# Depthwise convolution as plain fp32 matmuls with whole tap matrices, built by VectorE alone

**Profile.** One profiled execution on the slowest core, in us unless ns is written; L12 is line 12 of the kernel. 1 busy time (PEld: TensorE's weight loads), 2 busy tenths in 40 slices (PEclk: granted clock), 3 DMA queues, 4 the chain that ended last, 5 costly groups with the idle time before them and its releaser, 6 DMA issues.

```text
span 1068.6 us, 14714 instructions
## 1 busy us (share of the span) xinstructions
PE 855.6 (80%) x4137; PEld 717.0 (67%) x4138; DVE 642.5 (60%) x772; ACT 402.7 (38%) x524; POOL 419.3 (39%) x384
## 2 busy tenths in 40 slices
PE   0259999899899557999923899999999999989700
PEld 0148888788789555888723688777877787777500
DVE  1885567677675695545457577747454345357448
ACT  2240211102000115444320687747454444457432
POOL 3263023323431684222212366626432433245436
PEclk9959899999898778999955899999999999999955
DMA  8806331332321021121572699989665655574183
GB/s 293 305 3 193 126 112 60 128 93 63 121 79 40 6 87 70 60 74 64 216 279 95 222 357 360 373 317 341 246 223 193 257 219 196 193 286 152 67 346 152
DMA packets 49371, 188.85 MB, mean 177 GB/s; under 512 B 15794, under 2 KB 15922, under 8 KB 32946
## 3 DMA queue, kind: packets, MB, share of 16 engines
q1 hardware_dynamic: 42418, 166.84, 42.9%
q0 software_dynamic: 6912, 21.50, 5.8%
HBM read 171.02 MB, written 20.45 MB: 179 GB/s over the span
## 4 chain that ended last, share of the span: by engine, by line
PE 66%; DVE 11%; issue 7%; POOL 6%; DMA 4%; ACT 3%; SPq 1%; POOLq 1%; ACTq 0%; DVEq 0%
PE ps L1784 5%; PE ps L1786 5%; PE ps L1785 5%; PE ps L1825 4%; PE ps L1980 4%; PE ps L2004 4%; PE ps L1981 3%; PE ps L1985 3%; PE ps L1982 3%; PE ps L1983 3%; PE ps L1984 3%; PE ps L2006 3%; PE ps L2005 3%; PE ps L1875 3%; PE ps L1877 3%
## 5 line engine op out<-in xcount | busy, mean ns | idle before, releaser
L1046 ACT ACTIVATE pr_hi<-raw_gu 128x1024 fp32r (+1 forms) x128 | 132.2, 1057 | 85.1 <-PE ps L1985 53.7
L1478 DVE TENSOR_TENSOR pr_lo<-raw_gu,pr_hi 128x1024 fp32r<-128x1024 f32 x96 | 115.5, 1244 | 64.3 <-ACT pr_hi L1046 63.9
L653 POOL TENSOR_TENSOR mx<-taps_hi,eye 128x640 fp32r<-128x640 f32 x64 | 89.9, 1426 | 121.4 <-PE ps L1827 121.3
L779 POOL TENSOR_TENSOR pr_lo<-raw_gu,pr_hi 128x1024 fp32r<-128x1024 f32 x32 | 78.6, 2457 | 138.0 <-ACT pr_hi L1046 131.3
L1825 PE MATMUL ps<-mx,ut_hi 128*128 128x256 f32 x320 | 92.3, 380 | 25.9 <-DVE ut_lo L1255 17.1
L1784 PE MATMUL ps<-wi_hi,sp_hi 128*128 128x512 f32 x256 | 103.6, 405 | 0.1
L1475 DVE TENSOR_TENSOR pr_lo<-raw_d,pr_hi 128x1024 fp32r<-128x1024 f32 x48 | 64.6, 1378 | 63.9 <-ACT pr_hi L1040 63.9
L1785 PE MATMUL ps<-wi_lo,sp_hi 128*128 128x512 f32 x256 | 101.4, 396 | 0.0
L1786 PE MATMUL ps<-wi_hi,sp_lo 128*128 128x512 f32 x256 | 101.3, 396 | 0.0
L946 ACT ACTIVATE pre<-pre 128x256 f32<-128x256 f32 x32 | 13.3, 417 | 211.5 <-DVE pre L1291 211.5
L1825 PEld LDWEIGHTS ps<-mx,ut_hi 128*128 128x128 f32 x320 | 71.8, 224 | 28.5 <-DVE ut_lo L1255 18.1
(11 more groups left out here) (239 smaller groups left out, 1948.3 us busy)
## 6 DMA issues: line engine op xcount, KB each, us to landing
raw_d<-in_w_down SPq DMA_DIRECT2D x32, 1024.0 KB, 6.9
raw_gu<-in_w_gate SPq DMA_DIRECT2D x32, 1024.0 KB, 5.7
raw_gu<-in_w_up SPq DMA_DIRECT2D x32, 1024.0 KB, 7.0
ada_stage<-in_w_ada SPq DMA_DIRECT2D x64, 256.0 KB, 2.7
stage<-in_w_in SPq DMA_DIRECT2D x8, 1024.0 KB, 5.8
y_all<-y_rows SPq DMA_DIRECT2D x8, 1024.0 KB, 12.1
ada_first<-in_w_ada SPq DMA_DIRECT2D x3, 2048.0 KB, 19.2
xv<-in_x SPq DMA_DIRECT2D x4, 1024.0 KB, 17.9
```

Of the source, the lines that this page charges most:

```text
L1046: act.activation(pr_hi[:, slot_, :].rearrange("p (g n) -> p g n", g=2), raw_gu[:, bass.ds(q, 1), :, k, :].rearrange("p o g n -> p (o g) n" ...
L1478: dve.tensor_tensor(pr_lo[:, slot_, :].rearrange("p (g n) -> p g n", g=2), raw_gu[:, bass.ds(q, 1), :, k, :].rearrange("p o g n -> p (o g) ...
```

**Timings so far.**

| what | value |
|---|---|
| median time, 3 runs | 1070.44 us |
| profiled execution: its own time / its span | 1070.35 us / 1068.6 us |
| PE, PEld, DVE busy | 855.6, 717.0, 642.5 us |
| ACT, POOL busy | 402.7, 419.3 us |
| mean granted TensorE clock | 0.904 |
| line 1825, 128x256 convolution matmul, x320 | 92.3 us busy, mean 380 ns |
| line 1827, 128x128 convolution matmul, x320 | 78.0 us busy, mean 244 ns |
| line 653, Pool's tap matrix half, x64 | 89.9 us busy, mean 1426 ns |
| line 1247, VectorE's tap matrix half, x64 | 78.3 us busy, mean 1267 ns |
| line 1255, `ut_lo`, x16 | 10.6 us busy, mean 680 ns |
| lines 1299 and 1303, moves of the result, x32 each | 13.5 and 13.6 us busy |

**Task.**

```python
def depthwise_conv(u, w, b):                      # 31 taps, one filter per channel
    y = lax.conv_general_dilated(u, w[:, None, :], window_strides=(1,), padding='SAME',
                                 dimension_numbers=('NWC', 'WIO', 'NWC'),
                                 feature_group_count=u.shape[-1])
    return y + b

def conv_module(h, w_in, b_in, w_dw, b_dw, ln_g, ln_b, w_out, b_out):
    a, gt = jnp.split(h @ w_in + b_in, 2, axis=-1)
    u = a * jax.nn.sigmoid(gt)
    u = depthwise_conv(u, w_dw, b_dw)
    u = jax.nn.silu(layernorm(u, ln_g, ln_b))
    return u @ w_out + b_out
```

**Change tried.**

`ut` and `mx` become plain fp32, one copy of each. A tap is one fp32 matmul of 128 columns. There are 10 slots for tap matrices, which VectorE alone builds, spread over the projections from the first quarter on. ScalarE alone writes `ut`. The result of four groups is moved by one add with the bias. Pool no longer builds tap matrices, splits taps or splits output weights; VectorE and ScalarE do all of the output weights' splits, within the last quarter's convolution. The bias loads and the tap loads (two buffers) are issued by SyncE. TensorE's `columns(q)` moves behind the first transposition of the last quarter.

```diff
-MSLOTS = 4
+MSLOTS = 10
...
-        mx = seq("mx", [P, MSLOTS, ND, 2, P], F32R)
+        mx = seq("mx", [P, MSLOTS, ND, P], F32)
...
-            def ut(q, b):
+            def turned(q, b):
+                n = QB * q + b
+                act.wait_ge(ut_tr, ONE + n + 1)
+                if n >= 2:
+                    act.wait_ge(conv_done, ONE + BG * (n - 1))
+                act.activation(ut[:, b % 2, :, PAD:PAD + P],
+                               ps[:, UT[b % 2], :].rearrange("p (g a) -> p g a", g=BG), ACT.Copy).then_inc(ut_done, 1)
...
+            def make_m(n):
+                q, g = n // QG, n % QG
+                if g == 0:
+                    dve.wait_ge(taps_loaded[q % 2], 128 * (q // 2) + 128)
+                if n >= MSLOTS:
+                    dve.wait_ge(conv_done, ONE + n - MSLOTS + 1)
+                dve.tensor_tensor(mx[:, n % MSLOTS, :, :].rearrange("p d (i c) -> p d i c", i=NT),
+                                  taps[:, q % 2, g, :].rearrange("p (d i) -> p d i", d=ND).unsqueeze(3)
                                   .to_broadcast([P, ND, NT, GC]),
                                   eye16[:, :].unsqueeze(1).unsqueeze(1).to_broadcast([P, ND, NT, GC]),
-                                  ALU.mult).then_inc(mlo_done, 1)
+                                  ALU.mult).then_inc(m_done, 1)
...
+            def convolved(q, b):
+                n = QB * q + b
+                vo = xv[:, :, q * CQ + BG * GC * b:q * CQ + BG * GC * (b + 1)].rearrange("p i (g c) -> p g i c", g=BG)
+                dve.wait_ge(bdw_loaded[q % 2], 16 * (q // 2) + 16)
+                dve.wait_ge(conv_done, ONE + BG * (n + 1))
+                dve.tensor_tensor(vo, ps[:, CV[b % 2], :].rearrange("p (g i c) -> p g i c", g=BG, i=NT),
+                                  bdw_row[...]..., ALU.add).then_inc(v_done, 1)
...
             p = NQ - 1                            # VectorE, last quarter
-            first_m(p)
-            ut(p, 0)
-            ut(p, 1)
             column(p)
...
-            for b in range(QB):
-                for h in (2 * b, 2 * b + 1):
-                    convolved(p, h)
-                    if b + 1 < QB:
-                        make_m(p, BG + CG * h)
-                        make_m(p, BG + CG * h + 1)
-                if b < 2:
-                    split_wout(b)
-                if b + 2 < QB:
-                    ut(p, b + 2)
+            for k in range(2):
+                split_wout(k)
+            for n in range(QG * p + 8, QG * p + 10):
+                make_m(n)
+            for k in range(2, 4):
+                split_wout(k)
+            for n in range(QG * p + 10, QG * p + 14):
+                make_m(n)
+            convolved(p, 0)
+            dve.wait_ge(v_done, ONE + 3 * QB)
+            for i in range(NT):
+                quarter_moments(i, 2)
+            for n in range(QG * p + 14, QG * p + 16):
+                make_m(n)
+            convolved(p, 1)
+            split_wout(4)
+            split_wout(5)
+            convolved(p, 2)
+            split_wout(6)
+            split_wout(7)
+            convolved(p, 3)
...
                     for d in range(ND):           # TensorE, one group
-                        tok = slice(2 * PAD - d, 2 * PAD - d + P)
-                        uh, ul = ut_hi[:, b % 2, g, tok], ut_lo[:, b % 2, g, tok]
-                        pe.matmul(o, uh, mx[:, m, d].rearrange("p s n -> p (s n)"), start=(d == 0), stop=False,
-                                  skip_group_check=True)
-                        last = pe.matmul(o[:, 0:P], ul, mx[:, m, d, 0, :], start=False, stop=(d == ND - 1),
-                                         skip_group_check=True)
+                        last = pe.matmul(o, ut[:, b % 2, g, 2 * PAD - d:2 * PAD - d + P], mx[:, m % MSLOTS, d, :],
+                                         start=(d == 0), stop=(d == ND - 1), skip_group_check=True)
                     last.then_inc(conv_done, 1)
...
-            turn(NQ - 1, 0)
+                if q < NQ - 1:
+                    columns(q)
+                else:
+                    turn(q, 0)
+                conv(q - 1, QB - 1, range(CG, BG))
+            columns(NQ - 1)
             turn(NQ - 1, 1)
```

More of the change, by code:

```diff
@@ L40 @@
 CG = 2
-QH = QG // CG
 ND = 5
@@ L111, in dit_layer @@
         stage = seq("stage", [P, 2, 4096 // 2], F32)
-        mx = seq("mx", [P, MSLOTS, ND, 2, P], F32R)
+        mx = seq("mx", [P, MSLOTS, ND, P], F32)
         u = seq("u", [P, 2, QG, NT * GC], F32)
[L114 to L118, removed]
+        ut = seq("ut", [P, 2, BG, P + 2 * PAD], F32)
+        taps = seq("taps", [P, 2, QG, NM], F32)
         bin_row = seq("bin_row", [P, 2 * CQ], F32)
-        bdw_row = seq("bdw_row", [P, CQ], F32)
+        bdw_row = seq("bdw_row", [P, 2, CQ], F32)
         acc = seq("acc", [P, D], F32)
@@ L258, in dit_layer @@
         stage_loaded = [sem(f"stage_loaded{j}") for j in range(2)]
-        taps_loaded = sem("taps_loaded")
+        taps_loaded = [sem(f"taps_loaded{j}") for j in range(2)]
         brow_loaded = sem("brow_loaded")
-        bdw_loaded = sem("bdw_loaded")
+        bdw_loaded = [sem(f"bdw_loaded{j}") for j in range(2)]
         ada_loaded = [sem(f"ada_loaded{j}") for j in range(2)]
@@ L290, in dit_layer @@
         modc_done = sem("modc_done")
-        taps_split = sem("taps_split")
-        mhi_done = sem("mhi_done")
-        mlo_done = sem("mlo_done")
+        m_done = sem("m_done")
         ut_tr = sem("ut_tr")
-        uthi_done = sem("uthi_done")
-        utlo_done = sem("utlo_done")
+        ut_done = sem("ut_done")
         conv_done = sem("conv_done")
-        vb_done = sem("vb_done")
         v_done = sem("v_done")
@@ L437, in load_taps @@
                 for i in range(NT):
-                    sp.dma_start(taps_raw[GC * i:GC * i + GC, :, i + 1:i + 1 + TAPS],
-                                 w_dw[bass.ds(q, 1)].rearrange("q c g t -> (q c) g t")).then_inc(taps_loaded, 16)
+                    sp.dma_start(taps[GC * i:GC * i + GC, q % 2, :, i + 1:i + 1 + TAPS],
+                                 w_dw[bass.ds(q, 1)].rearrange("q c g t -> (q c) g t")).then_inc(taps_loaded[q % 2], 16)
             load_x(0)
@@ L457, in _, with load_bin, load_bdw @@
             sp.dma_start(rb_row[:, :], router_b.rearrange("(b n) -> b n", b=1).partition_broadcast(P)).then_inc(rw_loaded, 16)
-            sp.wait_ge(const_made, 6)
+            def load_bin(q):
+                if q > 0:
+                    sp.wait_ge(pre_done, NT * q)
+                sp.dma_start(bin_row[:, :], b_in[q:q + 1, :].partition_broadcast(P)).then_inc(brow_loaded, 16)
+            def load_bdw(q):
+                if q >= 2:
+                    sp.wait_ge(v_done, ONE + QB * (q - 1))
+                sp.dma_start(bdw_row[:, q % 2, :], b_dw[0:1, q * CQ:q * CQ + CQ].partition_broadcast(P)
+                             ).then_inc(bdw_loaded[q % 2], 16)
+            load_bin(0)
+            load_bdw(0)
+            load_bdw(1)
+            sp.wait_ge(const_made, 5)
             load_taps(0)
+            load_taps(1)
             def load_ada(q, n):
@@ L475, in _ @@
                 for n in range(2 * KT):
-                    if q > 0 and n == 4:
-                        sp.wait_ge(taps_split, 2 * q)
-                        load_taps(q)
+                    if q >= 2 and n == 4:
+                        load_bdw(q)
+                    if 1 <= q < NQ - 1 and n == 12:
+                        sp.wait_ge(m_done, QG * q)
+                        load_taps(q + 1)
                     load_ada(q, n)
+                if q < NQ - 1:
+                    load_bin(q + 1)
             for h in range(2):
@@ L597, in _ @@
         def _(pool):
-            for s_ in (acc_col, acc_done, conv_done, h2_tr, h2t_done, he_done, log_done, mlo_done, modc_done, rt_done, u_done, ut_tr, v_done, y0_done, y1_done):
+            for s_ in (acc_col, acc_done, conv_done, h2_tr, h2t_done, he_done, log_done, modc_done, rt_done, u_done, ut_tr, v_done, y0_done, y1_done):
                 pool.sem_inc(s_, ONE)
@@ L609, in _ @@
             pool.memset(nhalf[:, :], -0.5).then_inc(const_made, 1)
-            pool.memset(taps_raw[:, :, :], 0.0).then_inc(const_made, 1)
-            pool.memset(ut_hi[:, :, :, :].bitcast(F32), 0.0).then_inc(const_made, 1)
-            pool.memset(ut_lo[:, :, :, :].bitcast(F32), 0.0).then_inc(const_made, 1)
+            pool.memset(taps[:, :, :, :], 0.0).then_inc(const_made, 1)
+            pool.memset(ut[:, :, :, :], 0.0).then_inc(const_made, 1)
             pool.wait_ge(pool_chain, 4)
@@ L615, in _ @@
                                pattern=[[-1, P]], channel_multiplier=1).then_inc(const_made, 1)
-            pool.wait_ge(const_made, 6)
+            pool.wait_ge(const_made, 5)
             for b in range(2):
@@ L645, in _ @@
             pool.wait_ge(hlo_done, NT)
[L647 to L693, removed]
             def diagonal(j):
@@ L712, in _ @@
                     diagonal(3)
-                    split_wout(6)
```

(89 more changed lines are left out.)

64 lines of the change are left out of this document (15 added, 49 removed).

**Estimate beforehand.** TensorE bounds the stage while a projection runs beside the convolution; at quarter starts and through the last quarter it waits for operands. Savings of 23, 6.8 and about 4 us, 34 in sum, less 1: 1070.4 - 33 = 1037 us, range 1025 to 1053.

**Outcome.** The kernel now needs 3.5% less time.

The changed kernel takes 1032.92 us in the median (4 runs, 1031.75 to 1034.75), the kernel before 1070.85 us (4 runs, 1069.86 to 1072.83). The ratio is 0.9645, 95% interval 0.9624 to 0.9667: 37.9 us or 3.5% faster. The profiled execution took 1034.75 us, with a span of 1033.0 us.

What follows compares the result with a forecast made beforehand.

Steps and rivals of the forecast that it cites:

- a tap costs TensorE about the same as one plain fp32 matmul: TensorE, convolution: a tap takes about 0.23 to 0.24 us if load and stream overlap, 0 to 3 us more over 320 taps.
- The rival, in which the load is not hidden: TensorE's taps: 0.47 us each, 77 us added, about 1112 us; called unlikely, slower by over 0.2% given 0.05.
- The last quarter: Last quarter's convolution, 350.8 to 397.8 us: takes 24 us, 23 us saved, as TensorE's waiting for operands goes.
- VectorE's list of work: Last quarter's convolution: VectorE needs about 22 us (8 builds 6.4, 8 weight splits at about 1.2, moments and moves 6).
- Pool was taken to be silent: Last quarter's convolution: Pool silent, eight matrices left to build and ten slots, so TensorE needs 19 us.
- The two waits at the other quarters' starts: TensorE at the other quarters' convolution starts: two waits go, giving 17.1 - 10.3 = 6.8 us.
- The splits that no longer stand behind the last move: End of the convolution: splits that stood behind the last move now stand before it, about 4 us more gained.
- The fear that VectorE's builds in the first quarter cost a few microseconds: First quarter: VectorE, now with builds, has about 5 us of work for a tile's 5.4 us, could cost a few.
- the taps' 1 us of loss: TensorE, convolution: slower taps take 1 us off the 34 us gain.

**Why the prediction was right, and where a step was off.**

The main cause of the 37.9 us is that TensorE no longer waits for convolution operands; its own work hardly changed. The gain has three parts, read at the first matmul of the output projection, which starts 39.5 us earlier. Each is the difference of single traces, and is taken as good to about 2 us.

**The barrier at each quarter's start: 16.8 us.** In the kernel before, Pool waited until the whole convolution of a quarter had been moved before it loaded the bias, split the next taps and built, and the next quarter's convolution waited for that. With a build waiting only for the slot that it writes, and the bias load moved behind the first four builds, the kernel before took 1053.3 us in place of the 1071.8 us measured beside it. Its output projection began 16.8 us earlier, and its last projection already 11.3 us earlier, within 0.4 us of the changed kernel's.

**Pool's builds slowed VectorE's: about 8 us, and 5 to 9 us within the last quarter's convolution.** With the barrier gone and Pool's builds shrunk to 16 columns, the output projection began another 7.8 us earlier, 5.1 of them between the last projection and the last tap. The other way round, a Pool multiplication that nobody needs, put beside the builds of the changed kernel with four slots, cost 11.9 us, 8.9 of them in that stretch, and stretched a build from 0.76 to 1.30 us. In the Trainium skill, SBUF — State Buffer, section "SBUF: two separate sides", GpSimd and VectorE share a port pair that one instruction holds from its start to its end while the other waits, and a VectorE instruction with two SBUF inputs contends with a GpSimd one that reads SBUF. By that rule both kinds of build here collide, and the traces agree in direction; a build was held up by 0.5 us beside a Pool instruction of 1.9 us, not by the whole of it.

**The remaining 14.9 us** are fewer things to make and a better order, and the runs don't split them in full. With four slots in place of ten in the changed kernel the output projection began 3.4 us later, with the pair of fp32r matmuls put back 2.1 us later. The rest is about 9.4 us by subtraction. It holds Pool's weight splits and `diag` tiles, beside which four builds took 9.9 us in place of the 3.1 us at their pace without Pool, the low half of the transposed tile, one move of a result in place of four, and the weight splits that no longer stand behind the last move. How large each of these is was not measured: that share is argued, not shown.

Step by step:

- The step that a tap costs TensorE about the same as one plain fp32 matmul, if load and stream overlap, was right in kind. It was priced at 0 to 3 us more; measured, a tap fell from 0.23 to 0.223 us, and with the fp32r pair put back the output projection began 2.1 us later. The rival, in which the load is not hidden and 77 us are added, did not come about (added to 1037 us they make 1114, not the 1112 stated). The Trainium skill, TensorE: Matmul & The Clock Gate, section "LDWEIGHTS (loading the stationary operand)", gives a load's time in ns as its columns divided by 1.2, which makes an estimate of about 107 ns for 128 columns. The trace's pace of 112 ns per instruction, with a load and 128 columns in each, agrees with a load that runs beside the stream.
- The last quarter was forecast to fall from 47 to 24 us. The same stretch took 23.2 us, and from the last projection to the last tap the gain was 25.4 us for the 23 forecast. VectorE's list of work (8 builds, 8 splits, moments, moves), forecast at 22 us, was indeed as long as TensorE's: it was busy for 23.0 of the 23.2 us, and its last split ended 0.5 us behind the start of the last tap. Pool was taken to be silent, and was not quite: beside its two `diag` tiles (5.67 us) VectorE's first two splits and two builds took 4.11 and 3.31 us, where the next ones took 2.35 and, for two builds, 1.51. The other 1.6 us of the gain stand ahead of this stretch.
- The two waits at the other quarters' starts were sized at 6.8 us, by their idle time alone. **This is the step that missed:** the woven quarters gave 10.4 us, and 11.4 us with nothing but the barrier taken out of the kernel before. After each idle stretch TensorE ran its next taps at the low clock: pairs 0.43 us apart in place of 0.23 after the wait that ended at 214.0 us. The first such wait was followed by eight slow pairs, so its 3.4 us cost about 3.4 + 8 x 0.20 = 5.0 us. The ten pairs behind either wait took 3.9 us in place of 2.3, so the two cost 10.0 us in all. With only the barrier taken out there was no idle time, and the granted clock of these stretches (200 to 270 us, and from there to the last projection) went from 0.94 and 0.96 to 0.98 and 1.00.
- The splits that no longer stand behind the last move were sized at 4 us. From the last tap to the output projection the gain was 2.4 us: 19.2 us became 16.8.
- The fear that VectorE's builds in the first quarter cost a few microseconds did not come true: TensorE waited there for 0.3 us.

The forecast's sum was 33 us, against 39.5 us at the output projection and 37.9 us in the medians. The largest part that it lacked is the woven quarters' 3.6 us (10.4 for 6.8), and the low clock behind the two waits accounts for 3.2 of these. The last quarter gave 2.4 us more than forecast, the taps' 1 us of loss did not come, and 1.3 us stand ahead of the first projection, where nothing was forecast and the runs show no cause (that start lies anywhere from 75.9 to 79.3 us in the eight traces). The splits gave 1.6 us less. That the measured time came within 4.1 us of the forecast is in part luck: the shortfall of the splits and the 3.9 us given back near the end, which was not forecast, offset a part of the excess.

**What to carry to other kernels.**

Look for a wait on everything that came before where only one slot is needed; here such a wait, met at the starts of three quarters, cost 17 us of 1071 and could be removed alone. A wait of TensorE can cost more than its length: here the taps behind a wait of 3.4 us ran at the low clock for 3.5 to 4 us, and each wait cost 5.0 us. Price a wait with the spacing of the matmuls that follow it. Work given to Pool "for free" beside VectorE is not free where VectorE is on the path: read both engines' durations in the stretch where they overlap and where they don't.

**What the runs showed of the hardware that was not expected.**

- Small Pool instructions slowed VectorE less than large ones did. In the last quarter, with four of 128x160 (460 ns each) per build, four builds took 4.07 us; with one of 128x640 per build 5.18 us; with Pool idle 3.02 us. The median over all 64 builds shows neither (819 and 816 ns), since at least half of the builds were not slowed in either kernel. The small ones took 1.84 us for what one large instruction does in about 1.3 to 1.9, and made Pool itself late by 8.6 us.
- The granted clock also fell where TensorE was busy without a gap. In the kernel before, 16 matmul instructions of one column each ran from 338.5 to 342.1 us; the clock fell in their last part, and the next 12 pairs of taps were 0.43 us apart. Windows (length; busy PE, PEld, DVE, ACT, POOL; granted clock; DMA):

```profile
338.50:339.50 1.00, 1.00 (x6) 1.00 (x6) 0.72 (x2) 0.00 (x0) 0.00 (x0) 1.00 0.00 0
...
342.10:347.30 5.20, 5.20 (x26) 5.20 (x26) 0.52 (x2) 0.00 (x0) 0.00 (x0) 0.50 0.00 0
```

- These column matmuls, with strided weights (`acc`, step 8), took 3.74/16 = 0.23 us per instruction, mostly at the full clock. That is twice the 0.12 us of the router's matmuls with contiguous weights, although they stream one column and the router's 16. No run separates the stride from the other differences.
- Which experts get tokens moved the whole launch by 50 us when convolution values were changed (192 gate matmuls for 176). A kernel that leaves work out ahead of a router can't be compared by its end.
